# Two products in place of three for the 64-row sample tile: high and low token columns side by side in one 128-column stationary operand

## The diff under test

For the sample tile, the 64 high columns and the 64 low columns of the tokens are put next to each other, so that one 128-column stationary operand times the high weights gives both high x high (PSUM rows 0 to 63) and low x high (rows 64 to 127). A second product, high tokens times low weights, adds into rows 0 to 63. ScalarE then copies rows 64 to 127 to SBUF, and VectorE adds rows 0 to 63 to them; what read the PSUM bank before reads that sum. In the input projection VectorE also writes the low part a second time beside the high one. `x_high` grows by 512 elements for this; the buffer of the turned keys, which lay there, moves to other places, one of them in two halves, so that the copy of an even tile's turned keys becomes two. Two pairs of semaphores are merged to free two.

```diff
+        SAMPLE_GROUPS = (0, 1, 2, 4, 5, 6)
...
 # TensorE, input projection
+                    elif t == LAST:
+                        out = bank(k % 3)
+                        both = x_high[:, c, SEQ:SEQ + P]
+                        if c == 0:
+                            mm(out, both, high[:, c, :], start=True, stop=False)
+                        last = mm(out[0:DEC], x_high[:, c, SEQ:TOK], low[:, c, :], start=False, stop=False)
+                        if c > 0:
+                            last = mm(out, both, high[:, c, :], start=False, stop=c == KC - 1)
                     else:
...
 # TensorE, output projection
+                    if t == LAST:
+                        out, w_high, w_low = psum[b][:, hh, :], wout_high[hh][:, k, :], wout_low[:, k, cols]
+                        if k == 0:
+                            mm(out, mix_high[:, b, k, :], w_high, start=True, stop=False)
+                        last = mm(out[0:DEC], mix_high[:, b, k, 0:DEC], w_low, start=False, stop=False)
+                        if k > 0:
+                            last = mm(out, mix_high[:, b, k, :], w_high, start=False, stop=k == KC - 1)
+                        continue
...
 # ScalarE, the turned keys, then the input projection
+                if g == 1 and t < LAST and t % 2 == 0:
+                    A(khT_even[0], b[:, 0:2], ACT.Copy)
+                    A(khT_even[1], b[:, 2:4], ACT.Copy).then_inc(s_tre, 1)
...
+                    if t == LAST and g in SAMPLE_GROUPS:
+                        act.wait_ge(s_proj, k + 1)
+                        if g < 2:
+                            act.wait_ge(s_rope, 9 * g + LAST)
+                        elif g == 4:
+                            act.wait_ge(s_mr, t - 1)
+                        elif g == 5:
+                            act.wait_ge(s_ko[t % 2], 16 * (t // 2))
+                            act.wait_ge(s_tr, 18 + t - 1)
+                        A(sample_rows(g), b[DEC:P], ACT.Copy).then_inc(s_half, 1)
+                    if t == LAST and g in (2, 5, 6):
+                        act.wait_ge(s_whole, sample_no(g))
+                        act.sem_inc(s_freeA, 1)
...
 # ScalarE, output projection
+                    if t == LAST:
+                        act.wait_ge(s_op, n + 1)
+                        A(t1[0:DEC, n % 2], psum[n % 2][DEC:P].rearrange("p a b -> p (a b)"), ACT.Copy).then_inc(s_half, 1)
...
 # VectorE, input projection
+                    if t == LAST and g in SAMPLE_GROUPS:
+                        dve.wait_ge(s_half, sample_no(g))
+                        TT(sample_rows(g), sample_rows(g), bank(k % 3)[0:DEC], ALU.add).then_inc(s_whole, 1)
+                        dve.wait_ge(s_whole, sample_no(g))
...
+                        if i == LAST:
+                            TT(x_high[:, :, TOK:TOK + DEC], hT[:, :, rows], rows_high[:, :, rows].bitcast(F32), ALU.subtract)
...
 # VectorE, output projection: the low part beside the high one, and the sum
+                    if t == LAST:
+                        low_a, low_b = mix_high[:, b, 0:4, DEC:P], mix_high[:, b, 4:KC, DEC:P]
...
-                done(TT(x, psum[n % 2][0:r].rearrange("p a b -> p (a b)"), rows5[0:r, s], ALU.mult), s_ope, n + 1)
+                product = psum[n % 2][0:r].rearrange("p a b -> p (a b)")
+                if t == LAST:
+                    dve.wait_ge(s_half, len(SAMPLE_GROUPS) + 1)
+                    done(TT(x, x, product, ALU.add), s_whole, len(SAMPLE_GROUPS) + 1)
+                    product = x
+                done(TT(x, product, rows5[0:r, s], ALU.mult), s_ope, n + 1)
```

More of the change, by code:

```diff
@@ L207, in stream_step @@
         projected_s = named([("mix_high", r_tmp, 2 * KC * P), ("x_low", r_a, KC * TOK), ("win_low", r_w, 8192),
-                             ("x_high", r_m, KC * TOK), ("wout_high", r_sq, KC * 512), ("win_high", r_b + 4352, 4096),
+                             ("x_high", r_m, KC * (TOK + DEC)), ("wout_high", r_sq, KC * 512), ("win_high", r_b + 4352, 4096),
                              ("win_high_6", r_b + 8960, 4096)], F32R)
@@ L282, in stream_step, with turned_keys @@
         qhT = view(r_b, 4, TOK)
-        khT = [view(r_m + KC * TOK, 4, 128), view(r_tmp + 1536, 4, 128)]
+        khT_odd = view(r_tmp + 1536, 4, 128)
+        khT_even = [view(r_b + 8448, 2, 128), view(r_sq + C_END - C_MAIN + 2304, 2, 128)]
+        khT_sample = view(r_b + 8448, 4, DEC)
+        def turned_keys(t, h):
+            if t == LAST:
+                return khT_sample[:, h, :]
+            return khT_odd[:, h, :] if t % 2 else khT_even[h // 2][:, h % 2, :]
         kh = view(r_b + 8704, 9, 4, 128)
@@ L300, in stream_step @@
         gate_lin = view(r_tmp + 1024, 2, 512)
-        s_rot, s_const, s_rows, s_router = sem("rotations_in"), sem("const_in"), sem("rows_in"), sem("router_then_final_rows_in")
+        s_half, s_whole = sem("sample_half_moved"), sem("sample_halves_added")
+        s_rot, s_rows, s_router = sem("rotations_in"), sem("const_and_rows_in"), sem("router_then_final_rows_in")
         s_xb = [sem(f"x_in{i}") for i in range(3)]
@@ L312, in stream_step @@
         s_first = sem("first_high_parts_moved")
-        s_rowT, s_colv, s_csig, s_silu = [sem(n) for n in
-            ("rows_turned", "columns_ready", "c_sigmoid", "silu_ready")]
+        s_rowT, s_colv, s_silu = [sem(n) for n in
+            ("rows_turned_then_c_sigmoid", "columns_ready", "silu_ready")]
         s_ve, s_rstd, s_xn = sem("variance_ready"), sem("rstd_ready"), sem("x_normed")
@@ L509, in stream_step, with sample_no, sample_rows @@
                         NG + 4: [("wout", 1, 4), ("wout", 1, 5), ("wout", 1, 6), ("wout", 1, 7), ("mixed", 1)]}
+        SAMPLE_GROUPS = (0, 1, 2, 4, 5, 6)
+        def sample_no(g):
+            return SAMPLE_GROUPS.index(g) + 1
+        def sample_rows(g):
+            t = LAST
+            if g < 2:
+                return rope_c[0:DEC].rearrange("p h d -> p (h d)")
+            if g == 2:
+                return vr[0:DEC, t].rearrange("p h d -> p (h d)")
+            if g == 4:
+                return gate_lin[0:DEC, t % 2]
+            if g == 5:
+                return nat[t % 2][0:DEC].rearrange("p h d -> p (h d)")
+            return sv[0:DEC, t]
         def proj_parts(k):
@@ L659, in _ @@
         def _(sp):
-            sp.dma_start(cst, consts[:, 0:C_MAIN]).then_inc(s_const, 16)
+            sp.dma_start(cst, consts[:, 0:C_MAIN]).then_inc(s_rows, 16)
             for off, src, nr in ((0, c_prompt[0], 8), (8, c_sample[0], 8), (16, b_ada_mix[0], 24),
@@ L848, in mm @@
                 return pe_last[0]
-            pe.wait_ge(s_const, 16)
-            pe.wait_ge(s_rows, 96)
+            pe.wait_ge(s_rows, 112)
             nc.tensor.transpose(bank(7)[:, 0:72], rows[0:72, :], ident[0:72, 0:72]).then_inc(s_rowT, 1)
@@ L982, in ret @@
                         pe.wait_ge(s_kvs, i)
-                    mm(bank(4)[0:r, 0:r], khT[t % 2][:, h, 0:r], qhT[:, h, t * P:t * P + r],
+                    mm(bank(4)[0:r, 0:r], turned_keys(t, h), qhT[:, h, t * P:t * P + r],
                        start=True, stop=True).then_inc(s_sc, 1)
@@ L1321, in _ @@
             act.wait_ge(s_colv, 1)
-            A(csig, colv[:, 0:16], ACT.Sigmoid).then_inc(s_csig, 1)
+            A(csig, colv[:, 0:16], ACT.Sigmoid).then_inc(s_rowT, 1)
             for j in range(4):
@@ L1342, in turned @@
                         act.wait_ge(s_sc, 4 * t - 4)
-                    dst = khT[t % 2][:, :, 0:r]
+                    dst = khT_sample if t == LAST else khT_odd
                 else:
@@ L1347, in turned @@
                         act.wait_ge(s_first, 1)
-                b = bank(3 if n % 2 == 0 else 7)
-                A(dst, b.rearrange("p (h c) -> p h c", h=4)[:, :, 0:r], ACT.Copy).then_inc(s_tre, 1)
+                b = bank(3 if n % 2 == 0 else 7).rearrange("p (h c) -> p h c", h=4)
+                if g == 1 and t < LAST and t % 2 == 0:
+                    A(khT_even[0], b[:, 0:2], ACT.Copy)
+                    A(khT_even[1], b[:, 2:4], ACT.Copy).then_inc(s_tre, 1)
+                else:
+                    A(dst, b[:, :, 0:r], ACT.Copy).then_inc(s_tre, 1)
             for ev in events:
@@ L1360, in _ @@
                     b = bank(k % 3)
-                    if g == 2:
+                    if t == LAST and g in SAMPLE_GROUPS:
+                        act.wait_ge(s_proj, k + 1)
+                        if g < 2:
+                            act.wait_ge(s_rope, 9 * g + LAST)
[8 more added lines that the diff above has]
+                        act.sem_inc(s_freeA, 1)
+                    elif g == 2:
                         if t == 0:
@@ L1379, in _ @@
                             act.wait_ge(s_gm, t - 1)
-                        A(gate_sig[0:r, t % 2], b[0:r], ACT.Sigmoid).then_inc(s_gs, 1)
+                        if t == LAST:
+                            act.wait_ge(s_whole, sample_no(g))
```

(17 more changed lines are left out.)

## The computation

```python
proj = jnp.einsum('btd,de->bte', h, w_in)            # D = 1024 in, 7 pieces of 512 out
rq, rk, rv, rg, sq, sk, sv = jnp.split(proj, ...)
ret_o, ret_state = retention(rotary(rq, pos), rotary(rk, pos), rv, ret_state0)
ret_o = layer_norm_plain(ret_o) * ret_norm_g * silu(rg)
sb_o = rms_norm_plain(stick_breaking(sq, k_all, v_all, ...)) * sb_norm_g
mix = jnp.einsum('bte,ed->btd', concatenate([ret_o, sb_o]), w_out)
x = layer_norm(ALPHA * x + gate_m * mix)             # then a mixture of 16 experts, not touched
```

## Baseline

| | before |
|---|---|
| time, median of 3 runs | 1357.46 us (1355.62 to 1358.02) |
| profiled execution: span (its own time is not given apart from it) | 1355.4 us |
| TensorE matmul busy | 1291.7 us (95%), 7,353 instructions |
| VectorE / ScalarE / GpSimd busy | 738.8 (55%) / 555.5 (41%) / 274.4 us (20%) |
| share of the chain that ended last: PE / DVE / POOL | 82% / 5% / 4% |
| mean granted TensorE clock | 0.988 of full speed |

### One profiled run, no edit

The page is one execution under the profiler, slowest core; times in us unless marked ns, Lnnn a source line. Parts: engine busy times, 40 slices in busy tenths (PEclk is TensorE's granted clock), DMA queues, the critical chain, the costliest instruction groups (busy, mean ns, idle before and its releaser), DMA issues.

```text
span 1355.4 us, 20145 instructions
## 1 busy us (share of the span) xinstructions
PE 1291.7 (95%) x7353; PEld 999.7 (74%) x7354; DVE 738.8 (55%) x1024; ACT 555.5 (41%) x783; POOL 274.4 (20%) x431
## 2 busy tenths in 40 slices
PE   4999999999999989999999989999999999999994
PEld 2766678898787856666687867888888888888851
DVE  5733232424422066667777774558987242549648
ACT  0432022332213156566533252547775332457522
POOL 0133320002200056666421110000000000000053
PEclk9999999999999999999999989999999999999997
DMA  9853320102031162121433469668999261649774
GB/s 338 327 187 126 125 70 1 63 1 79 0 101 36 47 199 63 37 59 33 158 117 113 154 230 373 249 248 324 399 400 399 72 232 62 248 150 401 293 247 164
DMA packets 138921, 234.56 MB, mean 173 GB/s; under 512 B 57472, under 2 KB 59080, under 8 KB 138856
## 3 DMA queue, kind: packets, MB, share of 16 engines
q1 hardware_dynamic: 128584, 196.42, 40.7%
q0 software_dynamic: 6496, 23.60, 5.1%
q10 hardware_dynamic: 3776, 13.67, 2.5%
HBM read 197.98 MB, written 35.68 MB: 172 GB/s over the span
## 4 chain that ended last, share of the span: by engine, by line
PE 82%; DVE 5%; POOL 4%; DMA 3%; issue 3%; SPq 1%; ACT 1%; POOLq 0%; ACTq 0%; DVEq 0%
PE psum L847 75%; POOL arena L2171 3%; PE psum L1074 2%; DMA arena<-in_w_ada_mix 2%; PE psum L1275 2%; PE psum L1281 1%; DVE arena L2110 1%; DVE arena L2109 1%; PE psum L954 1%; DMA raw_even<-in_w_e_up 1%; DVE arena L2102 1%; DVE arena L2101 1%; PE psum L898 1%; DMA arena<-expert_rows,smalls 0%; SPq L668 0%
## 5 line engine op out<-in xcount | busy, mean ns | idle before, releaser
L847 PE MATMUL psum<-arena 128*64 128x128 f32 (+10 forms) x1540 | 169.6, 358 | 22.5 <-DMA arena<-in_w_ada_mix 14.8
L847 PE MATMUL psum<-win_high,x_low 128*128 128x512 f32 (+1 forms) x432 | 168.6, 390 | 0.0
L847 PE MATMUL psum<-win_high,x_high 128*128 128x512 f32 (+1 forms) x416 | 166.1, 399 | 0.0
L847 PE MATMUL psum<-high,h_high 128*128 128x512 f32 x416 | 162.7, 391 | 2.5 <-DVE h_low L2056 2.5
L847 PE MATMUL psum<-high,h_low 128*128 128x512 f32 x416 | 162.4, 390 | 0.0
L847 PE MATMUL psum<-win_low,x_high 128*128 128x512 f32 (+1 forms) x416 | 162.3, 390 | 0.0
L847 PEld LDWEIGHTS psum<-arena 128*64 128x64 f32 (+4 forms) x1540 | 85.9, 139 | 99.0 <-issue 68.9
L2051 DVE TENSOR_TENSOR low_even<-raw_even,high 128x2048 fp32r<-128x2048 f32 x48 | 107.9, 2286 | 37.5 <-ACT high L1559 37.2
L2051 DVE TENSOR_TENSOR low_odd<-raw_odd,high 128x2048 fp32r<-128x2048 f32 x48 | 107.8, 2286 | 37.3 <-ACT high L1559 37.3
L1883 DVE TENSOR_TENSOR_SCAN arena<-arena,psum 128x512 f32<-128x512 f32 (+3 forms) x112 | 108.2, 1003 | 18.5 <-ACT arena L1506 18.4
L2171 POOL TENSOR_TENSOR arena<-arena 128x512 f32<-128x512 f32 (+4 forms) x116 | 97.0, 836 | 9.3
(11 more groups left out here) (269 smaller groups left out, 2284.0 us busy)
## 6 DMA issues: line engine op xcount, KB each, us to landing
raw_even<-in_w_e_gate SPq DMA_DIRECT2D x8, 2048.0 KB, 10.5
raw_even<-in_w_e_up SPq DMA_DIRECT2D x8, 2048.0 KB, 16.7
raw_even<-in_w_e_down SPq DMA_DIRECT2D x8, 2048.0 KB, 15.6
raw_odd<-in_w_e_gate SPq DMA_DIRECT2D x8, 2048.0 KB, 10.5
raw_odd<-in_w_e_up SPq DMA_DIRECT2D x8, 2048.0 KB, 16.6
raw_odd<-in_w_e_down SPq DMA_DIRECT2D x8, 2048.0 KB, 15.7
win<-in_w_in SPq DMA_DIRECT2D x7, 2048.0 KB, 8.2
expert_rows<-arena ACTq DMA_DIRECT2D x26, 512.0 KB, 6.3
```

Source lines behind the costliest of these rows:

```text
L847: pe_last[0] = nc.tensor.matmul(*x, **y)
```

## Measured

The edit saved 0.57% of the run time.

The kernel got faster: 1349.52 us (median of 6 runs, 1347.69 to 1353.67) against 1357.74 us (median of 6). The ratio is 0.9943, with an interval from 0.9926 to 0.9961; that is 7.7 us less, between 5.3 and 10.0.

The account below looks back on a forecast made before the run. TensorE's matmul stream was taken to bound the kernel in both projections. 64 products fewer save 14.6 us; 14.6 - 1.8 - 1.3 - 0.3 = 11.2 us, so 1346.3 us, between 1342.0 and 1351.5 us.

Parts of the forecast that it names:

- The output projection: Output projection: 16 products fewer; the sum, a good microsecond on VectorE, expected hidden behind another tile's 11.6 us of TensorE work.
- behind a group another tile runs meanwhile and three banks hide them: Input projection: the sample piece's added copy and sum, about 0.60 and 0.67 us, cost nothing except after the last group.
- 1.8 us written off for one group: End of group 2: chain leaves TensorE for ScalarE's high parts of the next weights, unchanged in pace; 1.8 us saving lost.
- 1.3 us behind the last: After the last group, attention waits for the projection to be read: added copy and sum cost 1.3 us.
- 0.3 us for details: Split key copies and merged semaphores, counted as 0.3 us of cost.
- The way to the other side: ScalarE delivers next weights late at all six boundaries, 2.5 us each, 15 us: about 1359.5 us; chance of slower 0.03.

## Looking back

### Why the prediction was right, and which step was mis-sized

The prediction said 1346.3 us, 11.2 less than before, within 1342.0 to 1351.5. The kernel took 1349.5 us, 8.2 us less by the medians. The main cause of the outcome is the one forecast: 64 products of 512 columns fewer on TensorE, which the kernel waits for in both projections. With 0.2275 us from product to product that is 14.6 us, and the trace bears it out: the sample tile's products took 3.70 us where three in a row had taken 5.46. In the end 7.9 us of it arrived, 3.7 in the output projection and 4.2 in the input projection.

- **The output projection: right.** The forecast was that a copy and a sum of the sample's output would be hidden behind the next tile. The stage became 3.69 us shorter, with 16 x 0.2275 = 3.64 to be had; and in a kernel that issued three products again but kept all copies and sums it took 108.12 us, against 108.14 before.
- **The input projection: right in sign, the loss mis-sized.** The step was that "behind a group another tile runs meanwhile and three banks hide them", with 1.8 us written off for one group, 1.3 us behind the last and 0.3 us for details: 3.4 us of loss. It was 6.7 of 10.9 us. The sum asked who waits for the sample tile's results. What had been done in the sample tile's shadow it asked at the end of group 2 alone, where the chain before already showed TensorE waiting. That tile ends a group, and while it ran, ScalarE and VectorE made the next group's weight parts, behind their work on the last prompt tile. Shorten it, and TensorE arrives while that still goes on, also at ends where it had never waited.
- **Lost cover, 3.65 us, shown.** With the third product left out of the kernel before, and no copy, sum or wait added, the input projection became 7.27 us shorter and not 10.92. It lost 1.6 us at the end of group 1, 0.8 at group 2 and 1.3 at group 4; TensorE waited 2.1 us for low parts of the next weights, for which it had not waited there before, and 2.5 us in place of 1.9 for the turned keys of retention.
- **The added copies, sums and waits, 2.70 us, shown.** With three products again and all of that kept, the input projection took 2.70 us longer than before. Most of it is ScalarE, which stood 1.45 us behind VectorE's sum at the end of group 2 while TensorE waited for the next thing in ScalarE's order, the turned keys. With that wait moved later alone, TensorE's wait for the keys fell from 4.2 to 2.8 us. At most 0.2 us of the 2.70 is left for the split key copies and merged semaphores, for which 0.3 us was counted; no run shows them apart.
- **Group 2: near in size, partly by luck.** All 1.8 us of the shorter tile were written off there because the pace of ScalarE's high parts would not change; 2.5 us were lost. The pace did not change, but with the product left out alone only 0.8 us was lost, since these high parts began 4.47 us after the sample tile's first product where they had begun after 5.61. The other 1.7 us is the wait behind the sum, which the forecast had put at nothing there.
- **Groups 1 and 4, behind which nothing was written off, lost 1.2 and 1.3 us.** Little more than an order stood behind that: with a conditioning row and two normalising operations put behind the weight parts, and nothing else changed, TensorE's waits for low parts fell from 1.8 to 0.4 us. The input projection became 2.7 us shorter, 1.9 of it behind these two groups and 0.8 in group 3 at a higher clock.
- **The clock, not foreseen.** Group 3, which follows the wait for the keys, took 119.90 us against 119.07 before, 0.8 us more, at a granted clock of 0.72 against 0.86 from 240 to 252 us. That the longer wait is the cause is not shown: with the next weights put first the wait was 4.2 us again, the clock 0.86 and group 3 took 119.09 us. With both orders changed the clock there was 1.00, group 3 took 117.48 us, and the input projection was 9.99 us shorter than before; 1.6 us of that is the clock.
- **Behind the last group: right, and a little too dear.** 1.3 us was counted for a copy and a sum before attention; TensorE's wait there grew from 0.9 to 1.7 us, by 0.8.
- **The way to the other side** named the right mechanism, ScalarE held in its own order by sums, but at six ends of groups and at 2.5 us each. It held TensorE at one, by 1.45 us.

What stays open: what sets the clock behind group 2, since each figure of it comes from one execution; and why the kernel with three products and all copies lost 5.0 us over all when its input projection lost 2.7. In the trace of that kernel the difference lies in the start and in the part from routing on, which differ by several us between executions of any of these kernels.

### What to carry to other kernels

When a tile gets shorter, look not only at what waits for its result but at what the other engines did in its shadow; if they were preparing the next stage, the saving ends where that preparation ends. The chain of the kernel before shows only the waits that already hold it up, not those that a shorter tile uncovers. A wait put into an in-order engine also holds whatever stands behind it: place it as late as its own reader allows, and put what the bottleneck needs next ahead of what nobody waits for yet. To tell lost cover from added work, run the two halves: the saving with nothing added, and the additions with nothing saved.

### What the runs showed of the hardware that was not expected

- Half speed came back near short idling, but not each time. Behind TensorE's wait of 1.9 us in the kernel before, the granted clock from 248 to 252 us was 0.57; behind 4.2 us it was 0.50 in the same 4 us and 0.72 from 240 to 252 us, against 0.86 before. But the wait does not tell it: behind another wait of 4.2 us, with the next weights put first, the clock was 0.86 from 240 to 252 us, and behind a wait of 2.8 us it was 0.86 (244 to 256 us) with the sum awaited later alone and 1.00 with both orders changed. The Trainium skill's page "TensorE: Matmul & The Clock Gate" (What's actually happening) says that the clock has two levels, 1.2 and 2.4 GHz; that fits what is seen, 0.50 and 1.00 in single stretches.
- The 1.7 us wait before attention was followed by a clock of 0.65 (478 to 482 us) in the profile of the changed kernel, and attention took 0.8 us longer. In four other kernels with the same wait attention took 185.4 us, as before. So that part of the difference between the two profiles does not follow from the wait; it was seen in this one execution.
- Stationary operands of 128 and 64 columns in turn cost TensorE almost nothing: 16 products took 3.70 us, 0.231 us each, against 0.2275 us in a tile of 24 with one width.
